# Expert rows added to the residual in memory by the scatter, and a ring of 12 weight slots in a hybrid decoder layer

### Which function is being tuned?

```python
u2 = _rmsnorm(h, norm2_g[l])                      # h: 16 meta rows + 256 tokens, 2048 columns
h = h + hier_moe(u2, ...)
out = _rmsnorm(h, norm_f_g)[:, N_META:]

def hier_moe(u, ...):                             # 4 groups x 8 experts, FE = 512
    p_group = softmax(xt @ w_rg + b_rg);  g_idx, p_g = argmax, max
    e_logits = logits of the 8 experts of the chosen group
    top_v, top_i = lax.top_k(softmax(e_logits), 2)
    top_v = top_v / sum(top_v)
    combine = one_hot(group) * p_g * share of each chosen expert
    for g in range(N_GROUPS):
        hg = silu(xt @ w_g[g]) * (xt @ w_u[g])    # 2048 -> 512
        y = y + (hg * combine) @ w_d[g]           # 512 -> 2048
    return y
```

### What was edited?

The residual is written to memory (`token_sums`) before the routing. Each expert's rows are scattered there with an addition, so that no place per choice is needed. The shares are computed ahead of the loop and come, as a third column, out of the matmul that names an expert's rows; they scale the product of gate and up. The buffers for the residual, its hi and lo rows, the transposed rows and the routing are reused as six further slots, and SyncE waits for each of them to be free. The gather's matmuls now all run before the first gate matmuls. At the end the sums are read back once.

```diff
-        yk = Area(keep.at)("yk", [P, TT, 2, D])
+        done = Area(keep.at)
+        total = done("total", [P, TT, D])
+        gfb = done("gfb", [P, D])
...
+        resid_at = early_at
+        raw += [Area(at)(f"raw{RAW + i}", [P, UNIT])
+                for i, at in enumerate((u2t_at, resid_at, resid_at + 4 * UNIT, rl_at, rl_at + 4 * UNIT, routing_at))]
+        RING_ORDER = [(U_EXP + i) % RAW for i in range(RAW)] + list(range(RAW, RING))
+        token_sums = nc.dram_tensor("token_sums", [SEQ, D], F32)
...
# SyncE
-            for i in range(8):
+            def store_resid(cols):
+                sp.dma_start(sum_rows[:, :, cols], resid[:, :, cols]).then_inc(resid_stored, 16)
+
+            for i in range(RAW):
                 sp.wait_ge(lo_ready, X0 + 2 * (i - RAW) + 2)
                 load_first(i, 0)
-            steps_and_last(0)
+                if i == 2:
+                    sp.wait_ge(resid_ready, D // 512 - 1)
+                    store_resid(slice(0, D - 512))
+            sp.wait_ge(resid_ready, D // 512)
+            store_resid(slice(D - 512, D))
+            sp.wait_ge(logits, 1)
+            load_first(RAW, 0)
+            sp.wait_ge(resid_stored, 16 * 2)
+            sp.wait_ge(rl_ready, TT * (D // 512))
+            sp.wait_ge(quarters_sq, TT * (D // 512))
+            load_first(RAW + 1, 0)
+            for j in range(PER):
+                if j == 1:
+                    sp.wait_ge(xall_mm, KD)
+                elif j == 3:
+                    sp.wait_ge(weights_ready, 1)
+                elif j >= 4:
+                    sp.wait_ge(lo_ready, first_unit(j - 4, 0).h + 2)
+                load_step(1, j, 1)
+            loop_and_last(0)
...
+            sp.wait_ge(halves_used, X0 + ROUND_HALVES * n_rounds - 2 * SPLIT_DOWN)
+            sp.dma_start(gfb[:, :], norm_f_g.rearrange("(a d) -> a d", a=1).broadcast_to([P, D])).then_inc(gains_in, 16)
             sp.wait_ge(scattered, 16 * E * n_rounds)
             for t in range(TT):
-                for s in range(2):
-                    cols = slice(s * D // 2, (s + 1) * D // 2)
-                    sp.dma_start(yk[:, t, 0, cols], token_rows[:, t, 0, cols]).then_inc(yk_in[2 * t + s], 16)
+                cols = slice(0, D // 2)
+                sp.dma_start(total[:, t, cols], sum_rows[:, t, cols]).then_inc(sums_in[2 * t], 16)
...
# GpSimd
-                pool.indirect_dma_start(scratch[:, :], bass.IndirectOffsetOnAxis(ap=idx[:, 0:1], axis=0),
-                                        yrow[:, :], None, bounds_check=2 * SEQ - 1,
-                                        oob_is_err=False).then_inc(scattered, 16)
+                pool.indirect_dma_start(token_sums[:, :], bass.IndirectOffsetOnAxis(ap=idx[:, 0:1], axis=0),
+                                        yrow[:, :], None, bounds_check=SEQ - 1, oob_is_err=False,
+                                        compute_op=ALU.add).then_inc(scattered, 16)
...
# ScalarE, end
-                    act.wait_ge(summed, 2 * t + s + 1)
-                    act.activation(res[:, t, cols], resid[:, t, cols], ACT.Square,
+                    act.wait_ge(sums_in[2 * t + s], 16)
+                    act.activation(res[:, t, cols], total[:, t, cols], ACT.Square,
...
# VectorE
-                dve.scalar_tensor_tensor(out=up_sb[:, :], in0=up_sb[:, :], scalar=rscale[:, 0:1], in1=gate_sb[:, :],
+                dve.scalar_tensor_tensor(out=up_sb[:, :], in0=up_sb[:, :], scalar=rscale[:, 1:2], in1=gate_sb[:, :],
...
-            lo_unit(dve, U_EXP)
+            lo_of(dve, first_unit(0, 0))
             for q in range(4):
                 gathered_out(4 * q + 1)
                 gathered_out(4 * q + 3)
                 first_rows_lo(q, 0)
-                if q == 0:
-                    lo_unit(dve, U_EXP + 1)
-                    picked(0)
-                if q in (1, 2):
-                    lo_of(dve, first_unit(1 + q, 0))
+                if q == 1:
+                    lo_of(dve, first_unit(1, 0))
+            weights()
+            picked(0)
+            lo_of(dve, first_unit(2, 0))
+            lo_of(dve, first_unit(3, 0))
...
-            for t in range(TT):
-                for s in range(2):
-                    dve.wait_ge(yk_in[2 * t + s], 16 * 2)
-                    cols = slice(s * D // 2, (s + 1) * D // 2)
-                    own(dve.scalar_tensor_tensor(out=resid[:, t, cols], in0=yk[:, t, 0, cols], scalar=cw[:, t, 0:1],
-                                                 in1=resid[:, t, cols], op0=ALU.mult, op1=ALU.add))
-                    dve.scalar_tensor_tensor(out=resid[:, t, cols], in0=yk[:, t, 1, cols], scalar=cw[:, t, 1:2],
-                                             in1=resid[:, t, cols], op0=ALU.mult, op1=ALU.add).then_inc(summed, 1)
...
# TensorE
-                    pe.matmul(bank[7][0:SLOTS, 0:1], pick[:, t, :], rowid[:, t, bass.ds(e, 1)],
-                              start=(t == 0), stop=(t == TT - 1))
-                for t in range(TT):
-                    ins = pe.matmul(bank[7][0:SLOTS, 1:2], pick[:, t, :], stat2[:, t:t + 1],
+                    ins = pe.matmul(bank[7][0:SLOTS, 0:3], pick[:, t, :],
+                                    rows3[:, t, bass.ds(e, 1), :].rearrange("p e c -> p (e c)"),
                                     start=(t == 0), stop=(t == TT - 1))
...
-            gather(0)
-            gather(1)
-            first_gate(0, 0)
-            gather(2)
-            first_gate(1, 0)
-            gather(3)
-            first_gate(2, 0)
-            first_gate(3, 0)
+            for q in range(4):
+                gather(q)
+            for q in range(4):
+                first_gate(q, 0)
```

More of the change, by code:

```diff
@@ L35 @@
 RAW = 6
+RING = 12
 UNIT = 2048
@@ L80, in hybrid_layer @@
     SPLIT_DOWN = 2
-    assert GLA_BLOCKS % RAW == 0 and NB % RAW == 0 and PER % RAW == 0
+    assert GLA_BLOCKS % RAW == 0 and NB % RAW == 0 and PER == RING
     assert 2 * SEQ == 512 and 0 < SPLIT_DOWN < FE // P
@@ L115, in hybrid_layer @@
         lo = [keep(f"lo{i}", [P, HALF], F32R) for i in range(SPLIT)]
-        early = Area(keep.at)
+        early_at = keep.at
+        early = Area(early_at)
         resid = keep("resid", [P, TT, D])
@@ L201, in hybrid_layer @@
         res = Area(rl_at)("res", [P, TT, D])
-        gfb = Area(u2t_at)("gfb", [P, D])
         key = ex("key", [P, TT, E + 1])
-        rowid = ex("rowid", [P, TT, E + 1])
+        rows3 = ex("rows3", [P, TT, E + 1, 3])
         pick = ex("pick", [P, TT, SLOTS])
         idn = ex("idn", [SLOTS, E + 1], U32)
-        rscale = ex("rscale", [SLOTS, 1])
-        rowbase = ex("rowbase", [P, TT, 2])
+        rscale = ex("rscale", [SLOTS, 2])
+        idx = ex("idx", [SLOTS, 1], U32)
+        nil = ex("nil", [SLOTS, 1], U32)
+        first = ex("first", [P, E])
+        window = ex("window", [P, E], U32)
+        empty = ex("empty", [P, 1])
+        nrounds = ex("nrounds", [P, 1], U32)
+        sq2 = ex("sq2", [P, TT, D // 512])
+        routing_at = ex.at
+        place = ex("place", [P, 2 * SEQ])
+        onehot = ex("onehot", [P, TT, 2 * SEQ], F32R)
+        rowbase = ex("rowbase", [P, TT])
         mm = ex("mm", [P, TT, E], F32R)
@@ L211, in hybrid_layer @@
         ones_r = ex("ones_r", [P, P], F32R)
[L212 to L215, removed]
         upto = ex("upto", [P, E])
-        first = ex("first", [P, E])
         seat = ex("seat", [P, TT, 2])
-        window = ex("window", [P, E], U32)
-        empty = ex("empty", [P, 1])
         cw = ex("cw", [P, TT, 2])
@@ L223, in hybrid_layer @@
         limit = ex("limit", [P, 4])
-        nrounds = ex("nrounds", [P, 1], U32)
         rt = {}
@@ L231, in hybrid_layer @@
         esum = ex("esum", [P, 32])
-        sq2 = ex("sq2", [P, TT, D // 512])
-        scratch = nc.dram_tensor("expert_rows", [2 * SEQ, D], F32)
+        resid_at = early_at
+        raw += [Area(at)(f"raw{RAW + i}", [P, UNIT])
+                for i, at in enumerate((u2t_at, resid_at, resid_at + 4 * UNIT, rl_at, rl_at + 4 * UNIT, routing_at))]
+        assert len(raw) == RING and routing_at + 4 * UNIT <= SBUF_END
+        RING_ORDER = [(U_EXP + i) % RAW for i in range(RAW)] + list(range(RAW, RING))
+        token_sums = nc.dram_tensor("token_sums", [SEQ, D], F32)
         bank = [ctx.enter_context(nc.psum_tensor(f"bank{i}", [P, 512], F32)) for i in range(8)]
@@ L249, in hybrid_layer @@
         narrow_in = sem("narrow_in")
-        raw_in = [sem(f"raw_in{i}") for i in range(RAW)]
+        raw_in = [sem(f"raw_in{i}") for i in range(RING)]
         hi_ready = sem("hi_ready")
@@ L343, in hybrid_layer @@
         scatters = sem("scatters")
-        yk_in = [sem(f"yk_in{i}") for i in range(2 * TT)]
+        sums_in = [sem(f"sums_in{i}") for i in range(2 * TT)]
+        resid_stored = sem("resid_stored")
+        weights_ready = sem("weights_ready")
+        gains_in = sem("gains_in")
         out_ready = sem("out_ready")
         stat_zero = sem("stat_zero")
-        summed = sem("summed")
         idn_mm = sem("idn_mm")
@@ L395, in hybrid_layer @@
```

(116 more changed lines are left out.)

### Where does the old version spend its time?

One profiled execution on the slowest core, in us unless ns is written; L12 is line 12 of the kernel. 1 busy time (PEld: TensorE's weight loads), 2 busy tenths in 40 slices (PEclk: granted clock), 3 DMA queues, 4 the chain that ended last, 5 costly groups with the idle time before them and its releaser, 6 DMA issues.

```text
span 1530.0 us, 23313 instructions
## 1 busy us (share of the span) xinstructions
PE 1454.6 (95%) x6929; PEld 1012.2 (66%) x6929; DVE 1224.1 (80%) x1563; ACT 1031.3 (67%) x1337; POOL 405.7 (27%) x113
## 2 busy tenths in 40 slices
PE   6999999999998989999999999999999999999992
PEld 4998999989886756555555565556555655565550
DVE  4575455655654799999999999999999999999985
ACT  4563434334545578878887888788878887888762
POOL 3000000000000002343534354434443443444330
PEclk9999999999998899999999999999999999999996
DMA  9854555545553589999999999999999999999984
GB/s 209 222 158 124 133 138 148 157 136 190 171 190 111 189 332 416 422 420 411 415 420 419 417 420 420 418 419 416 421 422 420 416 423 420 420 410 421 416 331 166
DMA packets 172686, 486.85 MB, mean 318 GB/s; under 512 B 14080, under 2 KB 112448, under 8 KB 122320
## 3 DMA queue, kind: packets, MB, share of 16 engines
q1 hardware_dynamic: 168544, 476.42, 81.5%
q0 software_dynamic: 3520, 7.72, 1.8%
q10 hardware_dynamic: 576, 2.10, 0.3%
HBM read 479.90 MB, written 18.87 MB: 326 GB/s over the span
## 4 chain that ended last, share of the span: by engine, by line
PE 85%; DVE 8%; DMA 3%; issue 2%; ACT 1%; DVEq 0%; ACTq 0%; SPq 0%; POOLq 0%
PE bank L1892 16%; PE bank L1913 13%; PE bank L1893 12%; PE bank L1625 6%; PE bank L1627 6%; PE bank L1626 6%; PE bank L1903 5%; PE bank L1904 4%; DVE lo L423 3%; DVE yrow L1480 3%; PE bank L1933 2%; PE bank L1837 2%; PE bank L1835 2%; PE bank L1836 2%; DMA raw<-in_w_exp_gate_dram 1%
## 5 line engine op out<-in xcount | busy, mean ns | idle before, releaser
L423 DVE TENSOR_TENSOR lo<-raw,hi 128x1024 fp32r<-128x1024 f32 x636 | 735.0, 1212 | 37.8 <-ACT hi L417 34.1
L417 ACT CAST hi<-raw 128x1024 fp32r<-128x1024 f32 x636 | 632.7, 1046 | 172.0 <-DMA raw<-in_w_exp_gate_dram 110.9
L1892 PE MATMUL bank<-hi,xs 128*128 128x512 f32 x1024 | 436.4, 426 | 19.8 <-DVE lo L423 19.6
L1893 PE MATMUL bank<-lo,xs 128*128 128x512 f32 x1024 | 406.1, 397 | 0.0
L382 DVE TENSOR_TENSOR lo<-raw,hi 128x1024 fp32r<-128x1024 f32 x134 | 163.2, 1224 | 187.4 <-ACT hi L374 187.1
L666 POOL DMA_INDIRECT expert_rows<-yrow,idx x32 | 194.0, 6062 | 408.8 <-DVE yrow L1480 326.5
L1892 PEld LDWEIGHTS bank<-hi,xs 128*128 128x128 f32 x1024 | 193.3, 189 | 156.1 <-DVE lo L423 117.0
L374 ACT CAST hi<-raw 128x1024 fp32r<-128x1024 f32 x134 | 139.7, 1048 | 180.5 <-PE bank L1627 141.6
L659 POOL TENSOR_TENSOR idx<-idn,nil 64x1 uint32<-64x1 uint32 x32 | 188.4, 5888 | 220.4 <-DMA expert_rows<-yrow,idx 184.8
L1625 PE MATMUL bank<-uh,hi 128*128 128x272 f32 (+1 forms) x784 | 227.9, 291 | 2.9 <-DVE lo L382 2.9
L1913 PE MATMUL bank<-raw,hf 128*64 128x512 f32 x512 | 226.6, 595 | 0.0
(11 more groups left out here) (316 smaller groups left out, 1268.9 us busy)
## 6 DMA issues: line engine op xcount, KB each, us to landing
raw<-in_w_exp_gate_dram SPq DMA_DIRECT2D x128, 1024.0 KB, 9.4
raw<-in_w_exp_up_dram SPq DMA_DIRECT2D x128, 1024.0 KB, 7.6
raw<-in_w_exp_down_dram SPq DMA_DIRECT2D x128, 1024.0 KB, 9.3
raw<-in_w_in_dram SPq DMA_DIRECT2D x48, 1024.0 KB, 6.2
raw<-in_w_out_dram SPq DMA_DIRECT2D x16, 1024.0 KB, 5.1
resid<-in_x_dram SPq DMA_DIRECT2D x1, 2048.0 KB, 8.7
resid<-in_x_dram POOLq DMA_DIRECT2D x1, 2048.0 KB, 11.1
yk<-expert_rows SPq DMA_DIRECT2D x4, 512.0 KB, 8.0
```

The source lines that it names most:

```text
L417: act.copy(hi[(u.h0 + s) % SPLIT][:, :], raw[u.slot][:, s * HALF:(s + 1) * HALF]).then_inc(hi_ready, 1)
L423: dve.tensor_tensor(lo[(u.h0 + s) % SPLIT][:, :], raw[u.slot][:, s * HALF:(s + 1) * HALF], hi[(u.h0 + s) % SPLIT][:, :].bitcast(F32), ALU. ...
L1892: pe.matmul(bank[b][:, :], x, part(hi[g], i % 2, 512), start=(q == 0 and i == 0), stop=False)
L1893: ins = pe.matmul(bank[b][:, :], x, part(lo[g], i % 2, 512), start=False, stop=(q == 3 and i == 3))
```

### How long did it take before?

| | |
|---|---|
| median of 3 runs | 1531.28 us (1530.92 to 1532.52) |
| profiled execution | 1531.76 us, span 1530.0 us, mean granted clock 0.982 |
| TensorE busy | 1454.6 us (95%) |
| VectorE busy | 1224.1 us (80%) |
| ScalarE busy | 1031.3 us (67%) |
| HBM read / written | 479.90 MB / 18.87 MB |

### What happened to the run time?

New time over old: 0.9965, so close to no change.

The changed kernel took 1527.91 us (median of 20 runs, 1526.15 to 1533.52) and the kernel before 1533.04 us (20 runs, 1530.92 to 1537.7). The ratio is 0.9965, 95% interval 0.9957 to 0.9972: faster by 5 us, where 22 us were forecast.

A forecast was written before the change was run, and what follows sets the result against it. The prediction took the stream of weights to bound the kernel through the expert steps. Its terms summed as 1531 - 16 - 9 + 1 + 3 = 1510 us; it predicted 1509 us, between 1498 and 1521.

The forecast's parts named there:

- The stream of weights bounds the expert loop, and whoever slows it moves the end: First to last full expert step: weights stream at 418 GB/s, DMA share 1.01, is the bound; end moves only with it.
- Six more slots recover about 16 us of the 21 us that the stream leaves unmoved between 503 and 563 us: Routing and gather: six more 1 MB slots let SyncE load through them, recovering 16 us of 21 us of stream.
- The first conversions come 5 us later: Start of the expert loop: the first conversions come some 5 us later, counted within the 16 us recovered.
- VectorE leaves 1.4 us in each step: Expert loop: VectorE, busy 28.59 of 30 us, leaves about 1.4 us in each of 31 steps, 43 us in all.
- Each adding scatter costs the stream 0.1 us, 3 us in all: Under the stream: 32 scatters that read their destination first, estimated at 0.1 us each, cost 3 us of full queues.
- The tail gives 8 us net (9 us less 1 us for the last scatter): Kernel's end: readback about 3 us and adds 7.7 us less, squares some 2 us more, net 9; last scatter 1 longer.
- The strongest way to the other side: Expert loop: adding scatter holds DMA queues 1.5 us more per expert, 48 us, time about 1555 us; chance of slower 0.05.

### Why was the prediction wrong?

It foresaw 1509 us and the kernel took 1527.91 us against 1533.04 us before. The main cause is the addition in the scatter: it costs 15.7 us (1512.22 us with the same kernel and an overwriting scatter), nearly all that the longer ring brings, where 4 us had been allowed for it. That the change came out faster all the same, as forecast, is owed to the 5 us of its other parts and not to the ring. The terms of the forecast add up to 1510 us, not 1509. A step here is one expert of the loop, from transposes to transposes.

- *The stream of weights bounds the expert loop, and whoever slows it moves the end.* Right for the kernel before, and in the changed kernel from the thirteenth step on. Doubling the time of 512 packets, beside 384 units of 128 packets each of weights, moved the loop's last transposes by 14.3 us and the end by 15.7 us. In the first twelve steps the changed kernel's engines set the pace (29.6 us a step).
- *Six more slots recover about 16 us of the 21 us that the stream leaves unmoved between 503 and 563 us.* Right in size, and partly by luck. With loads held to 6 units ahead the changed kernel took 1545.77 us, 17.9 us more; with overwriting scatters the same step was worth 15.8 us. What set the size was not the unmoved part but the slots: a stock of six units is 15 us of stream (2.5 us each at 30.4 us for 12). Three units more than before (9 instead of 6) had landed ahead of 503 us, by the packet records, outside the stretch that was read; in it only 2 MB more were moved. The stock was used up at the difference between the stream's step and the engines' step: 12 steps x (30.9 - 29.6) is 15.6 us.
- *The first conversions come 5 us later.* The loop's first transposes were 2.4 us later. This has a price: with the overwriting scatter and loads held to 6 units ahead, the loop began 2.6 us later than before the change and its last transposes came 3.0 us later. With the longer ring it was not measured apart.
- *VectorE leaves 1.4 us in each step.* Too much. Where loads were never late, a step lasted 29.6 us against 30.4 us before, 0.8 us less. VectorE was busy 29.36 of 30 us there, but the chain there runs mostly through TensorE, which the forecast set aside: it was busy 29.55 of 30 us before the change and 29.80 in these steps, and its matmuls make up 93.5% of that chain. Over 31 steps 0.8 us is still 25 us, more than the stock, so this did not cost anything here.
- *Each adding scatter costs the stream 0.1 us, 3 us in all.* This is the step that failed, and it had no row under it. The additions cost 14.3 us in the loop, about 0.5 us in each step once the stock is used up (30.9 instead of 30.4 us). A row's packet of 8 KB holds its DMA engine for 0.638 us instead of 0.317 us. In the traces the addition shows in this time alone: packets and bytes of the scatter are the same, and the HBM read total is 2.10 MB lower (477.80 instead of 479.90 MB), the readback's half. The rows are not spread evenly. The packets under way at once in the 32 scatters show how the slots are grouped: the rows in slots 2i and 2i+1 go out one after the other (at most n/2 of n packets at once in the changed kernel), those in 2i, 2i+1, 2i+32 and 2i+33 too (at most n/4 with four rows in them), and rows in different groups side by side (up to 16 at once with one row in each). The reading of this is one DMA engine for each group. An expert's rows (5 to 32, 16 in the mean) fill the slots from 0 up. So, if a group keeps its engine from scatter to scatter, as the steps with other slots suggest, some engines carry two rows of nearly every expert and others almost none. Whatever uses a unit first waits for all 16 updates of its semaphore. In 1200 to 1400 us the first and the last of the 16 are 2.1 us apart in the median before the change, 18.1 us in the changed kernel and 12.9 us with the overwriting scatter and the same ring. The step of the loop goes with the busiest engine in the runs measured. Taking two plain packets (0.63 us) off the 30.4 us of before leaves 29.8 us for the weights; two adding packets on top give 31.1 us (30.9 to 31.1 measured). The 29.8 us also come out of the weights' packets alone: 96 of them an engine and step (12 units of 128 packets, shared evenly by 16 engines, an estimate), at 0.314 us in the mean and a DMA share of 1.01, are 29.8 us. With four rows in a group the step was 32.5 us (32.4 by the same sum) and the kernel took 1572.22 us; some of that may be TensorE's clock, granted at 0.95 there instead of 1.00, and the weights' packets took 0.326 us in the mean in this kernel, which stays unexplained. With the first 16 rows of an expert one on each engine the late steps fell to 30.6 us in the mean and the kernel to 1516.29 us, at a clock as in the changed kernel (0.985). Its steps with up to 16 rows last 30.3 or 30.4 us and those with more 30.9 or 31.0, while the changed kernel's last 30.9 or 31.0 us with 6 rows as with 32 (the one with 5 rows lasts 30.5 us). Bytes, packets and additions were the same in all three kernels, so what sets the price is the load of the busiest engine, not the total.
- *The tail gives 8 us net (9 us less 1 us for the last scatter).* It gave 5.8 us. The readback (7.43 to 4.75 us), the adds (7.7 us), the squares (2.2 us) and the last scatter (1.1 us) came about as forecast; together they are 7.1 us, where the forecast's own terms give 7.7 and were written as 8. Forgotten was ScalarE's table load of 1.28 us, which before had run while VectorE was adding.
- *The strongest way to the other side, an addition that holds the queues for 1.5 us more per expert.* The mechanism was the right one, with 0.5 us in a step instead. It was named as the rival and priced at 48 us, while the sum held 0.1 us: both without a measured packet. That the cost depends on which engine the rows fall on was foreseen nowhere.

### What carries over to other kernels?

In a loop bound by the DMA stream, price a small scattered transfer by its packets on the busiest engine: find how many packets each engine gets and how long one holds it, and ask whether the rows can sit one on each engine. A deeper ring gave its stock once here (15 us) and not a faster stream (late steps of 30.4 us with 6 units ahead and of 30.3 to 30.5 us with 12 slots, both with the overwriting scatter); how quickly it pays is the difference between the stream's step and the engines' step, so compare early and late steps of the loop before judging it by the total. A gain that equals a loss looks like no effect: the four combinations of two parts showed 16 us each way under a result of 5 us.

### What was not expected of the hardware?

The indirect scatter that adds float32 rows of 8 KB in memory held a DMA engine for 0.638 us a row, twice the 0.317 us of the overwriting one, with the same bytes in the queue's account (0.88 MB in 200 us, at 2.2% instead of 1.1% of the engines).

With the ring of 12 slots the DMA engines seem to drift apart: the 16 updates of a weight unit's semaphore are spread over 18.1 us in the median, over 2.1 us with 6 slots (1200 to 1400 us). The same DMA view of the changed kernel, 1440 to 1500 us in 40 slices:

```profile
DMA  9999999999989999999954433368722210120000
GB/s 388 421 431 426 426 426 415 431 431 415 415 300 399 410 415 421 437 426 431 399 186 164 186 158 153 164 197 366 311 115 109 104 82 38 27 33 6 0 0 0
```

and of the kernel before:

```profile
DMA  9999999999999999999999999999820011000000
GB/s 426 437 410 431 415 421 431 426 366 431 322 388 431 437 410 421 426 415 426 432 426 421 421 426 421 426 421 410 350 120 16 0 33 33 0 0 0 0 0 0
```

Before, the stream ends at once near 1483 us: 16 of its packets are under way at 1482.8 us and 3 at 1484.8 us. After, it falls to half or less near 1470 us, while weights are still on their way until 1488.6 us, when the last unit lands; the rise from 1479 us on is the 1 MB of the final gains, issued at 1479.2 us. The chain of the changed kernel has the wait for one of the last expert's down units (start, us, what):

```profile
1456.29 27.30 DMA raw<-in_w_exp_down_dram
```

The reading that fits is that the engines with few rows had run ahead through the 12 slots and were done, while those with two rows of each expert still had their parts to bring. The two kernels with permuted slots agree. With four rows on one engine, 14 of the 16 updates of the last unit come within 0.8 us, the other two 14.8 and 19.4 us after the first; with one on each, the 16 are spread over 13.1 us. The DMA line for the 60 us around the end of their streams, first with four rows on one engine (1480.5 to 1540.5 us), then with one on each (1430.7 to 1490.7 us); their gains are issued at 1519.8 and 1470.0 us:

```profile
DMA  9999999998989999999911111157911000020100
DMA  9999999999999999999999987689943300400000
```

Counted in the packet records shortly before the gains, 2 of the weights' packets of 8 KB are under way with four rows on one engine, 6 in the changed kernel and 11 or 12 with one row on each; in the kernel before there are 16 up to the end. In 1200 to 1400 us of the kernel before, all packets counted, 16 are under way in 80% of the time and 17 or 18 in 17%, at a DMA share of 1.01. The trace does not name the engine of a packet, so which engines are the late ones is inferred and not seen directly.
